# Regrouping the down projection of a convolutional FFN and adding a ninth seven-product column pair (decoder step, float32 on Trainium2)

**Trace summary.** The page is one execution under the profiler, slowest core; times in us unless marked ns, Lnnn a source line. Parts: engine busy times, 40 slices in busy tenths (PEclk is TensorE's granted clock), DMA queues, the critical chain, the costliest instruction groups (busy, mean ns, idle before and its releaser), DMA issues.

```text
span 867.2 us, 17354 instructions
## 1 busy us (share of the span) xinstructions
PE 848.2 (98%) x6884; PEld 798.8 (92%) x6884; DVE 553.9 (64%) x981; ACT 364.2 (42%) x652; POOL 76.9 (9%) x149
## 2 busy tenths in 40 slices
PE   7999999999999999999999999999999999999994
PEld 6988877789999999877899999999999999999994
DVE  6444246678584633465454899679688796796754
ACT  7302143366453711354333665345254353452452
POOL 2320000000000000000000331101012011010200
PEclk9999999999999999999999999999999999999998
DMA  8898699731233465579134222233223322332223
GB/s 309 264 366 293 211 328 328 243 99 43 57 99 119 149 243 180 184 282 375 49 114 133 87 74 73 85 105 95 86 82 89 120 75 84 112 96 66 77 73 104
DMA packets 50146, 131.25 MB, mean 151 GB/s; under 512 B 5939, under 2 KB 8503, under 8 KB 49810
## 3 DMA queue, kind: packets, MB, share of 16 engines
q1 hardware_dynamic: 48064, 124.40, 43.6%
q0 software_dynamic: 1712, 5.62, 1.8%
q10 hardware_dynamic: 290, 0.12, 0.1%
HBM read 123.12 MB, written 7.00 MB: 150 GB/s over the span
## 4 chain that ended last, share of the span: by engine, by line
PE 82%; DVE 1%; DMA 1%; issue 1%; ACT 0%; SPq 0%; DVEq 0%
PE proj L1180 53%; PE proj L1136 3%; PE proj L1197 2%; PE score L1264 2%; PE score L1263 2%; PE score L1262 2%; PE score L1431 2%; PE proj L1199 2%; PE proj L1198 2%; PE T L1264 1%; PE T L1263 1%; PE T L1262 1%; PE score L1397 1%; PE T L1273 1%; PE T L1416 1%; PE score L1466 1%
## 5 line engine op out<-in xcount | busy, mean ns | idle before, releaser
L1180 PE MATMUL proj<-a_hi,w_hi 128*128 128x272 f32 (+1 forms) x740 | 160.0, 291 | 6.3 <-DVE w_lo L1890 6.1
L1531 ACT ACTIVATE w_hi<-w_raw 128x1024 fp32r<-128x1024 f32 (+2 forms) x128 | 118.4, 931 | 111.8 <-PE proj L1180 85.0
L1180 PE MATMUL proj<-a_lo,w_hi 128*128 128x272 f32 (+1 forms) x740 | 158.4, 289 | 0.0
L1180 PE MATMUL proj<-a_hi,w_lo 128*128 128x272 f32 (+1 forms) x740 | 158.3, 288 | 0.0
L1867 DVE TENSOR_TENSOR w_lo<-w_raw,w_hi 128x1024 fp32r<-128x1024 f32 (+2 forms) x128 | 136.3, 1070 | 31.5 <-ACT w_hi L1531 31.4
L1180 PEld LDWEIGHTS proj<-a_hi,w_hi 128*128 128x128 f32 x740 | 118.5, 189 | 13.1 <-issue 6.7
L1180 PEld LDWEIGHTS proj<-a_lo,w_hi 128*128 128x128 f32 x740 | 118.9, 190 | 0.0
L1180 PEld LDWEIGHTS proj<-a_hi,w_lo 128*128 128x128 f32 x740 | 118.3, 190 | 0.0
L1180 PE MATMUL proj<-d_hi,w_hi 128*128 128x272 f32 x448 | 92.6, 288 | 0.0
L1180 PE MATMUL proj<-d_hi,w_lo 128*128 128x272 f32 x448 | 92.3, 288 | 0.0
L1180 PE MATMUL proj<-d_lo,w_hi 128*128 128x272 f32 x448 | 92.2, 288 | 0.0
(11 more groups left out here) (360 smaller groups left out, 1654.4 us busy)
## 6 DMA issues: line engine op xcount, KB each, us to landing
w_raw<-in_w_up SPq DMA_DIRECT2D x28, 512.0 KB, 3.6
w_raw<-in_w_in SPq DMA_DIRECT2D x21, 512.0 KB, 3.9
early_pages<-in_cache_k SPq DMA_DIRECT2D x32, 256.0 KB, 5.2
pages<-in_cache_v SPq DMA_DIRECT2D x32, 256.0 KB, 5.3
c_pages<-in_cache_mem_k SPq DMA_DIRECT2D x16, 512.0 KB, 6.6
c_pages<-in_cache_mem_v SPq DMA_DIRECT2D x16, 512.0 KB, 6.1
p_raw<-in_w_up SPq DMA_DIRECT2D x16, 512.0 KB, 4.0
w_raw<-in_w_down SPq DMA_DIRECT2D x32, 256.0 KB, 2.7
```

Of the source, the lines that this page charges most:

```text
L1180: mm = pe.matmul(tile_banks(n)[:, half, 0:width], wt, act[:, at, half * HALF:half * HALF + width], start=(k == 0 and a == 0), stop=(k == w ...
L1531: act.activation(w_hi[:, n % W_HI_RING, 0:kt, :], w_raw[:, n % W_RING, 0:kt, :], ACT.Copy).then_inc(w_hi_ready, 1)
```

**Starting point.**

| | before |
|---|---|
| time, median of 3 (us) | 869.44 |
| the profiled execution's own time (us) | 869.0 |
| its span in the trace (us) | 867.2 |
| PE busy (share of the span) | 848.2 us (98%), 6884 matmuls |
| DVE (VectorE) busy | 553.9 us (64%) |
| ACT (ScalarE) busy | 364.2 us (42%) |
| mean granted TensorE clock | 0.995 of full speed |

**Task.**

```python
def conv_ffn(h, prefix, w_up, conv_w, conv_b, w_down):
    up = h @ w_up                                            # 1024 -> 2 x 2816
    c, new_state = causal_dwconv(up, prefix, conv_w, conv_b) # three taps over the tokens
    g, u = c[..., :D_FF], c[..., D_FF:]
    return (jax.nn.silu(g) * u) @ w_down, new_state          # 2816 -> 1024

    ...
    xp = xp + fp
    xs = xs + fs
    ...
y_prompt = rmsnorm(xp, norm_final_w)
y_sample = rmsnorm(xs, norm_final_w)
```

**Change tried.** The last group of six columns (16 to 21) is split in two groups of three (16 to 18 and 19 to 21). So there are six sets of eight down tiles; those of the last two groups span three k-blocks each (18 matmuls a tile, where those of the group of six had 36), and the number of down matmuls stays as it was. Column 21 becomes the ninth pair. The down tiles of the earlier groups are dealt out as (2, 4, 2) over columns 16 to 18 and (2, 2, 2) over 19 to 21; the two left over follow the last product. Around them the order of weight splits moves: in the last stage the splits for tile f + 3 stand ahead of the add of tile f, where those for f + 2 stood, and in column 21 the splits of the first two last down tiles stand between the products' steps. The last down tile is cut after two of its three k-blocks.

```diff
--- before.py
+++ after.py
@@ -38,8 +38,8 @@
 NPAGES = PAST // PAGE
 GROUPS, GB = 2, 4
 SELF_UNITS = SEQ // P * HEADS
-FFN_GROUPS = [range(0, 4), range(4, 8), range(8, 12), range(12, 16), range(16, 22)]
-PAIRED = list(range(5, 20, 2))
+FFN_GROUPS = [range(0, 4), range(4, 8), range(8, 12), range(12, 16), range(16, 19), range(19, 22)]
+PAIRED = list(range(5, 22, 2))
 DIST = 384
 W_RING, W_HI_RING = 4, 3
 C_PAGE_RING = 8
@@ -87,11 +87,17 @@
 LAST_DOWN = f"down{len(FFN_GROUPS) - 1}"
 
 
+DOWN_BESIDE = {4: (2, 4, 2), 5: (2, 2, 2)}
+
+
 def beside_of(i):
 
     g = next(g for g, group in enumerate(FFN_GROUPS) if i in group)
-    j = i - FFN_GROUPS[g][0]
-    return [(f"down{g - 1}", "add", n) for n in (2 * j, 2 * j + 1)] if g and j < 4 else []
+    if g == 0:
+        return []
+    counts, j = DOWN_BESIDE.get(g, (2, 2, 2, 2)), i - FFN_GROUPS[g][0]
+    first = sum(counts[:j])
+    return [(f"down{g - 1}", "add", n) for n in range(first, first + counts[j])]
 
 
 def make_ffn_order():
@@ -101,11 +107,12 @@
         for i in group:
             beside = beside_of(i)
             if i in PAIRED:
-                q = PAIRED.index(i)
-                order += [("prod", q, r) for r in (1, 2)] + beside[:1] + [("prod", q, r) for r in (5, 6)]
-                order += beside[1:] + [("prod", q, r) for r in (7, 3, 4)]
+                q, half = PAIRED.index(i), len(beside) // 2
+                order += [("prod", q, r) for r in (1, 2)] + beside[:half] + [("prod", q, r) for r in (5, 6)]
+                order += beside[half:] + [("prod", q, r) for r in (7, 3, 4)]
             else:
                 order += [("up", "gate", i), ("up", "up", i)] + beside
+    order += [(f"down{len(FFN_GROUPS) - 2}", "add", n) for n in range(sum(DOWN_BESIDE[len(FFN_GROUPS) - 1]), KT)]
     return order + [(LAST_DOWN, "add", n) for n in range(KT)]
 
 
@@ -357,39 +364,45 @@
             s.append(("prod", q, r))
             if r == 2:
                 s += [("pair_out", q, 1), ("pair_out", q, 2)]
-                if not beside_of(i):
-                    s += [("pair_hi", q, 1), ("pair_split", q, 1)]
             if r == 6:
                 s += [("pair_out", q, 5), ("pair_out", q, 6)]
             if r == 3:
-                s += [("pair_out", q, 7), ("pair_out", q, 3), ("up_in", i, 0)] + [("w_lo", late)] * bool(beside_of(i))
+                s += [("pair_out", q, 7), ("pair_out", q, 3), ("up_in", i, 0), ("w_lo", late)]
+                if i == FT - 1:
+                    s += [("w_hi", late + 1), ("w_lo", late + 1)]
             if r == 4:
-                s += [("taps", i, 0), ("pair_out", q, 4), ("pair_load", q + 1), ("up_in", i, 1), ("taps", i, 1), ("gate", i)]
-                s += [("sums", q + 1)] * (i + 2 in PAIRED) + [("act", i)]
+                s += [("taps", i, 0), ("pair_out", q, 4), ("pair_load", q + 1), ("up_in", i, 1), ("taps", i, 1)]
+                if i == FT - 1:
+                    s += [("w_hi", late + 2), ("w_lo", late + 2)]
+                s += [("gate", i)] + [("sums", q + 1)] * (i + 2 in PAIRED) + [("act", i)]
             continue
         f = TILE[phase, kind, n]
         hi, lo = split_next(f)
         s.append(("tile", f))
         if phase != "up":
-            q = FFN_ORDER[j - 1][1] if FFN_ORDER[j - 1][0] == "prod" else None
-            if q is not None and FFN_ORDER[j - 1][2] == 6:
+            before, behind = FFN_ORDER[j - 1], FFN_ORDER[j + 1]
+            if behind[0] == "prod" and behind[2] == 7:
                 late = f + 2
                 s += hi + [("add", f)]
+            elif before == ("prod", len(PAIRED) - 1, 4):
+                s.append(("add", f))
+            elif behind[0] == LAST_DOWN:
+                s += [("w_hi", f + 3), ("w_lo", f + 3), ("add", f)]
             else:
                 s += hi + lo + [("add", f)]
-                if q is not None:
-                    s += [("pair_hi", q, 1), ("pair_split", q, 1)]
-                if FFN_ORDER[j - 1][0] == "up":
-                    i = FFN_ORDER[j - 1][2]
-                    if i + 1 in PAIRED:
-                        s.append(("pair_split", PAIRED.index(i + 1), 2))
-                    s.append(("act", i))
+            if before[0] == "prod" and before[2] == 2:
+                s += [("pair_hi", before[1], 1), ("pair_split", before[1], 1)]
+            if before[0] == "up":
+                i = before[2]
+                if i + 1 in PAIRED:
+                    s.append(("pair_split", PAIRED.index(i + 1), 2))
+                s.append(("act", i))
             continue
         i, second = n, kind == "up"
         soon = PAIRED.index(i + 1) if i + 1 in PAIRED else None
         if not second and i == 0:
             s.append(("norm", "up"))
-        if soon is not None and beside_of(i):
+        if soon is not None and i >= len(FFN_GROUPS[0]):
             after_hi, after_lo = split_next(f + 1)
             hi, lo = ([], []) if second else (hi + after_hi, lo + after_lo)
         s += hi + [("up_in", i, int(second))] + lo
@@ -412,7 +425,7 @@
     s += [("half_tile", TILE[LAST_DOWN, "add", n]) for n in range(2)]
     for n in range(KT - 1):
         f = TILE[LAST_DOWN, "add", n]
-        hi, lo = split_next(f)
+        hi, lo = split_next(f + 1)
         s += [("tile", f)] + hi + lo + [("add", f)]
         if 0 < n < KT - 1:
             s += [("squares", n - 1, "x"), ("apply", "final", n - 1)]
@@ -1208,7 +1221,7 @@
                 kt = TILES[LAST]["kt"]
                 cols = slice(LAST_CUT[half], LAST_CUT[half + 1])
                 out = proj[LAST % 2][:, half, 0:cols.stop - cols.start]
-                for k in range(4) if part == 0 else range(4, kt):
+                for k in range(kt // 2 + 1) if part == 0 else range(kt // 2 + 1, kt):
                     w_h, w_l = w_hi[:, LAST % W_HI_RING, k, :], w_lo[:, LAST % W_RING, k, :]
                     at = FFN_GROUPS[-1][k] % KT
                     pe.matmul(out, w_h, hi[:, at, cols], start=(k == 0), stop=False)
```

**Outcome.** The kernel now needs 1.3% more time.

The changed kernel took 880.6 us (median of 4 runs, 879.01 to 882.53), the kernel before 869.1 us in the same comparison. The ratio is 1.0126 (95% interval 1.0112 to 1.0140): slower by 11.5 us. The profiled execution took 880.73 us and its span is 877.8 us, 10.6 us longer than before.

The account below looks back on a forecast made before the run. The prediction took TensorE as the bound in the FFN. It summed -1.5 + 5.0 + 1.1 + 0.3 + 0.8 = +5.7 us, less the old 0.2 wait, to about +5.5: 874.9 us, range 872.0 to 878.5.

Parts of the forecast that it names:

- the old 0.2: FFN in the kernel before: TensorE's only wait for the FFN's data after 560 us, 0.2 us for one add.
- Seven products instead of eight save 1.5 us: Ninth pair: it takes seven products of 12 matmuls instead of eight, minus 1.5 us.
- The add stands behind the column's chain, so TensorE idles for 5 us: Behind column 21's last product: bank free about 9.5 us later, two down tiles cover 4.5 us; plus 5.
- In the last stage the split ahead of the add costs 1.1 us and then 0.3: Last stage: rounding, split and add, 1.9 us, against 0.75 us of matmuls; plus 1.1, perhaps 0.3 over the next tiles.
- Less work covers the last halves, +0.8: At the end: six matmuls instead of twelve cover the last halves' add and 0.43 us square; plus 0.8.
- The strongest way to the other side, an early add and 868.0 us: Behind column 21: VectorE reaches the add early enough, only the 1.5 us of matmuls counts, 868.0 us; no separate chance.

**Why the prediction had the direction and the mechanism right and the size too small.**

The prediction was 874.9 us, slower by 5.5, with a range up to 878.5; the changed kernel took 880.6 us, slower by 11.5. The main cause of the outcome is the place of one add in VectorE's order. Behind the last product of column 21 come two left-over down tiles, and then the half tiles, the first two tiles of the last stage begun without their last k-block. The first left-over tile holds the PSUM bank that the first half tile needs, and VectorE empties it only behind the taps, gating and split of column 21. TensorE stood idle for 4.9 us, and its clock fell to half for the matmuls behind: together 7.3 us. With the two left-over adds moved forward and nothing else, the kernel took 876.1 us, 4.5 us less than the changed one; 1.7 us of shorter waits stayed in that place, and the clock did not fall.

The account, from the traces of the two kernels (us, +10.6 in the span):

| term | predicted | found |
|---|---|---|
| 12 matmuls fewer, 0.125 each | -1.5 | -1.5 |
| wait for the bank of the first half tile | +5.0 | +4.9 |
| half clock behind it: 30 matmuls in 6.15 where 3.75 is usual | none | +2.4 |
| later waits for adds in the last stage, 1.24 + 0.54, less the old 0.2 | +1.2 | +1.6 |
| column 20, bank of an up tile emptied late | none | +0.3 |
| the end: from VectorE's add of the seventh of the eight last down tiles to the first scaling of the norm, 4.92 against 5.80, in which the eighth tile has 18 matmuls (2.25) fewer | +0.8 | +1.4 |
| first scaling to the end of the span, 12.4 against 11.7 | none | +0.7 |
| sum | +5.5 | +9.8 |

About 0.8 us of the span is not placed; 0.2 of it lies ahead of the stage that was changed. The medians lie 11.5 apart, 0.9 more than these two spans; other executions of the changed kernel had spans of 877.0 to 879.1 us.

- *Seven products instead of eight save 1.5 us.* This holds for the matmul work by count (6872 matmuls against 6884) and cadence; it has not been measured alone, because no kernel ran the ninth pair without new waits. As the one change to the kernel before, the pair made it 8.9 us slower (878.5 us): TensorE waited 5.3 us for the split of the pair's weights, and its clock fell there too. Column 20 has no down tiles in that kernel, so nothing covers the rounding and splitting. In the full change, the down tiles dealt to column 20 cover it, and that wait is gone.
- *The add stands behind the column's chain, so TensorE idles for 5 us.* Right: forecast 9.5 us from the product to the free bank (its terms add up to 9.7), measured 839.85 - 830.39 = 9.5, from the start of the tile behind the product to the end of the add. The idle time was 4.9 us. The durations read from paired column 19 carried over.
- *What follows the wait runs as before.* This was the step that failed, and it was not written down as a step at all: the sum took every matmul at 0.125 us and priced the idle stretch at its own length. It cost 2.4 us, the largest part of the miss of 6.0. By itself it would have given 877.3 us, still inside the range; the smaller terms of the table, mis-sized or left out in the same direction, took the time past it. The trace shows the granted clock at 1.00 before the wait and 0.50 from 838 us on, and 0.205 us for each of the next 30 matmuls. With 38 otherwise useless matmuls in the wait, those 30 took 4.01 us at a clock of 1.00, 2.1 us less, though the wait for the bank was as long; the kernel took 878.8 us against 880.6, with overlapping intervals. The clock gate, as the Trainium skill ("TensorE: Matmul & The Clock Gate", "Part 1: The HAM clock gate") describes it, has the two states 1.2 GHz when idle and 2.4 GHz when busy; by that rule, the trace agrees, with levels of 0.50 and 1.00 and mixtures only in stretches that hold a switch.
- *In the last stage the split ahead of the add costs 1.1 us and then 0.3.* The waits were 1.24 and 0.54 us. The mechanism is shown for the first: with the add ahead of the split as well, on top of the adds moved forward, it fell from 1.24 to 0.16 us, though the time hardly moved (875.9 us). The later wait stayed (0.62) under that order. By the traces it ends a chain that the sum did not have: a weight transfer of 2.4 us, which starts only when a tile ends, a rounding, ScalarE's load of a function table, 1.28 us, and the first square behind it, and in VectorE's order the split or the sum of squares ahead of the add. No run took one of these links away. The Trainium skill ("ScalarE: Activation LUTs", "What ACT_TABLE_LOAD costs") gives 1.283 us for the load, and the trace has the same; it adds a drain of 1.38 us, which this trace does not show: the next activation starts at 850.39, right behind the load that began at 849.09. Before, the load was as long, but beside tiles of 36 matmuls (4.5 us) TensorE had no wait behind it.
- *Less work covers the last halves, +0.8.* Mis-sized: it was 1.4. The norm's sum matmul also waited 0.6 us for the last sum of squares on VectorE, which I had not counted.
- *The output is as before.* This was not said but taken for granted and cost 0.7 us. The last part of the output took 4.1 us from issue to landing in the changed kernel, 3.6 before. The kernel with the ninth pair alone has 3.6 and the one with the groups alone 4.1, so in one trace of each it goes with the groups of three. Why, no run here shows.
- *The strongest way to the other side, an early add and 868.0 us.* It did not happen, and with the adds really moved forward the kernel was still 6.5 us above the kernel before. The groups of three cost by themselves: with the groups of three and no ninth pair the kernel took 878.4 us, 8.8 above before: TensorE waited 5.5 us in five places for adds that stand behind VectorE's chain of a column or behind weight splits, and which the down tiles of 2.25 us are too short to cover; behind the longest wait, 1.96 us, the clock fell. I had expected 872 to 873.5 there. The two halves of the change cost 8.9 and 8.8 us alone and 11.5 together, so neither can be called free, and each removes some of the other's waits.

What stays open: the 0.8 us not placed, the 0.7 us of the slower output, and which link of its chain makes the later wait in the last stage.

**What to carry to other kernels.**

When small tiles go round two PSUM banks, look at where the draining instruction stands in the in-order queue of the engine that drains it, not at how busy that engine is: VectorE was busy 64% of the span, yet one add behind 9 us of a column's chain stopped TensorE for 4.9 us. Cutting a stage into smaller tiles keeps the matmuls and shrinks the time in which every other engine's chain must fit. And price an idle stretch of TensorE as the stretch plus the matmuls at half clock that may follow it: here 4.9 us cost 7.3, while behind waits of 1.2 to 1.3 us the clock stayed at 1.00.

**What the runs showed of the hardware.**

- How short a wait was enough for the clock to fall. After TensorE had been busy, waits of 5.3, 4.9 and 1.96 us were followed by a granted clock of 0.50; waits of 1.29 and 1.24 us left it at 1.00. The price behind the fall was 2.4 us (30 matmuls) after 4.9 us of idling, and about 1.7 us (96 matmuls in 13.74 us instead of 12.0) after 1.96 us. So this wait of 2 us cost nearly double.
- Extra matmuls with no use kept the clock at 1.00 over the wait, and the 30 matmuls behind it took 2.1 us less. The time gained is small and not clear of the noise (878.8 against 880.6 us, with overlapping intervals).
